# Weight tiles kept in DRAM as bf16 after their first load, and the norms at the job joints in other slots

## The edit

1. **Copies.** A tile that is loaded for the first time is also written back: in slot "first use", SP waits until the tile has landed and stores it as bf16 in a DRAM tensor (`k1_in`, `k2_in`, `k1_out`, `k2_out`, `k_kv`, `k_q`, `k_cx`, `k_gb`, `k_mo`), 83 stores in all. All later loads of that weight read the copy and do not cast. First loads are those of job 0 (chunks 11 to 21 and all `out` tiles of f1), job 1 (chunks 0 to 10 of f1), job 3 (all of f2) and half 0 (the mixer). `xk`, `xv`, `xqT`, `xoR`, `kq` and `vo` are left as they were. A load that overwrites a tile that is being kept waits for that store too.
2. **Norms of the joints.** `FN j+1 q` gets slots of its own for load, square, scaling and transpose. Counted from the end of job j, in the middle joints: (-34, -26, -23, -16), (-22, -17, -14, -13), (-13, -10, -8, -7) and (-7, -2, 1, 2), where they were (-22, -19, -17, -16), (-18, -15, -13, -12), (-13, -10, -8, -7) and (-9, -6, -4, -3). Job 0's end and job 6's have lists of their own.
3. **Spread transposes.** The two transposes of a pair stand in neighbouring slots, with a unit between them, in `FN`, `N1` and `N2`.
4. **Sums.** `ssA` and `ssC` are put in bank 7 and no longer take a turn in the pool `x`.

```diff
+def kept_at(key):
+    if key[0] in ("xk", "xv", "xqT", "xoR") or key[1] in ("kq", "vo"):
+        return None
+    if key[1] in ("in", "out"):
+        st = JOBS[key[0]][0]
+        j = 3 if st == "f2" else 1 if key[1] == "in" and key[2] < FH else 0
+        return (j, *key[1:])
+    return (0, *key[1:])
...
-            at = [end - 21, end - 17, end - 13, end - 9] if j == 0 else \
-                 [end - 19, end - 15, end - 8, end - 5] if j == 6 else [end - 19, end - 15, end - 10, end - 6]
...
+            first = [(-36, -28, -25, -18), (-24, -19, -17, -16), (-16, -13, -11, -10), (-11, -8, -6, -5)]
+            mid = [(-34, -26, -23, -16), (-22, -17, -14, -13), (-13, -10, -8, -7), (-7, -2, 1, 2)]
+            last = [(-34, -26, -23, -16), (-22, -17, -14, -13), (-13, -10, -8, -7), (-13, -6, -4, -3)]
+            for q, (load, sq, scaled, transposed) in enumerate(first if j == 0 else last if j == 6 else mid):
...
+                    put(end + load, "xload", nk, i)
+                    put(end + sq + i, "sq", nk, i)
+                    put(end + scaled, "xn", nk, i)
+                    put(end + transposed + i, "T", nk, i)
+                put(end + sq + 1, "newton", nk)
...
-                put(2 * q - 3, "T", ("N1", H, q), i)
+                put(2 * q - 3 + i, "T", ("N1", H, q), i)
...
-            b = open_bank(key, "x")
+            b = open_bank(key, 7)
...
-            for s in seen.need(*[("tileread", k) for k in under],
+            for s in seen.need(*[("tileread", k) for k in under], *[("kept", k) for k in under if is_kept(k)],
+                               ("kept", kept(key)) if kept(key) is not None and kept(key) != key else None,
...
+        def keep(key, stored):
+            t = views[key]
+            for s in seen.need(("tile", key)):
+                e.wait_ge(*s)
+            e.dma_start(out=placed(key, True).rearrange("p (k n) -> p k n", n=t.shape[2]), in_=t[:, :, :]).then_inc(
+                *stored.tick(("kept", key)))
...
         for k in range(NS):
+            for pair in keeps[k]:
+                keep(*pair)
             for step in steps[k]:
```

More of the change, by code:

```diff
@@ L261, in plan @@
             put(b + 60, "gF", ("FN", j + 1))
[L262 to L273 removed]
+            first = [(-36, -28, -25, -18), (-24, -19, -17, -16), (-16, -13, -11, -10), (-11, -8, -6, -5)]
+            mid = [(-34, -26, -23, -16), (-22, -17, -14, -13), (-13, -10, -8, -7), (-7, -2, 1, 2)]
+            last = [(-34, -26, -23, -16), (-22, -17, -14, -13), (-13, -10, -8, -7), (-13, -6, -4, -3)]
+            for q, (load, sq, scaled, transposed) in enumerate(first if j == 0 else last if j == 6 else mid):
+                nk = ("FN", j + 1, q)
+                for i in range(2):
+                    if not (j == 6 and q >= 2):
+                        put(end + load, "xload", nk, i)
[3 more added lines that the diff above has]
+                put(end + sq + 1, "newton", nk)
     b1 = base[1]
@@ L277, in plan @@
     put(b1 - 14, "gM", (0, "mix"))
-    norm(("N1", 0, 0), b1 - 6, b1 - 6, b1 - 5, b1 - 4)
-    norm(("NH",), b1 - 5, b1 - 5, b1 - 4, b1 - 3, 1)
-    norm(("N1", 0, 1), b1 - 3, b1 - 3, b1 - 2, b1 - 1)
+    for i in range(2):
+        put(b1 - 6, "sq", ("N1", 0, 0), i)
+        put(b1 - 4, "xn", ("N1", 0, 0), i)
+        put(b1 - 3 + i, "T", ("N1", 0, 0), i)
+        put(b1 - 3, "sq", ("N1", 0, 1), i)
+    put(b1 - 6, "newton", ("N1", 0, 0))
+    norm(("NH",), b1 - 5, b1 - 5, b1 - 3, b1 - 1, 1)
+    put(b1 - 3, "newton", ("N1", 0, 1))
+    for i in range(2):
+        put(b1 - 2, "xn", ("N1", 0, 1), i)
+        put(b1 + i, "T", ("N1", 0, 1), i)
     for H in range(8):
@@ L351, in plan_half @@
             put(55 + 2 * q, "xn", ("N2", H, q), i)
-            put(57 + 2 * q, "T", ("N2", H, q), i)
+            put(57 + 2 * q + i, "T", ("N2", H, q), i)
     if H < 7:
@@ L523, in build_program @@
     s_tab = [sig(f"table_stored{i}", 16) for i in range(2)]
+    s_kept = [[sig(f"{n}_tile_kept{i}", 16) for i in range(8)] for n in ("ffn", "mix")]
     s_prod = [sig(f"product_stored{i}", 16) for i in range(2)]
@@ L1495, in tile_src, with kept, placed, is_kept @@
             return {"xk": wxk_d, "xv": wxv_d, "xqT": wxq_d, "xoR": wxo_d}[key[0]].ap()[key[1] * 128:(key[1] + 1) * 128, :]
+        if key[1] in ("kq", "vo"):
+            return {"kq": kq_d, "vo": vo_d}[key[1]].ap()[key[2] * 128:(key[2] + 1) * 128, :]
+        return placed(key, kept(key) is not None and kept(key) != key)
+    def kept(key):
+        first = kept_at(key)
+        return first if first is not None and key[0] >= first[0] else None
+    def placed(key, copy):
         if key[1] == "in":
-            return win_d[JOBS[key[0]][0]].ap()[key[2] * 128:(key[2] + 1) * 128, :]
+            st = JOBS[key[0]][0]
+            return (kept_d[st, "in"] if copy else win_d[st]).ap()[key[2] * 128:(key[2] + 1) * 128, :]
         if key[1] == "out":
             j, _, fh, n, p = key
[L1500 to L1508, removed]
+            st, i = JOBS[j][0], fh * 2 + n
+            return (kept_d[st, "out"] if copy else wout_d[st]).ap()[i * 128:(i + 1) * 128, 2048 * p:min(2048 * p + 2048, 5632)]
+        d = kept_d[key[1]] if copy else {"kv": wkv_d, "q": wq_d, "cx": wcx_d, "gb": wgb_d, "mo": wmo_d}[key[1]]
+        i = 0 if key[1] == "kv" else key[2] * 2 + key[3] if key[1] == "mo" else key[2]
+        return d.ap()[i * 128:(i + 1) * 128, :]
+    def is_kept(key):
+        return kept_at(key) == key
     def tile_loads():
@@ L1653, in load_tables @@
                     e.dma_start(out=sinT[p, 0:128], in_=sin_d.ap()[0:32, 1024:1152]).then_inc(*s_csh.tick(("csh",)))
+        keeps = [[] for _ in range(NS)]
+        for n, ring in enumerate((tF, tM)):
+            for key, _, _ in ring.order:
+                if is_kept(key):
+                    keeps[ring.of[key]["from"]].append((key, s_kept[n][ring.of[key]["i"] % 8]))
+        def keep(key, stored):
[4 more added lines that the diff above has]
+                *stored.tick(("kept", key)))
         load_hF(0, 0)
```

11 lines of the change are left out of this document (10 added, 1 removed).

## What the kernel has to compute

```
h = x + 0.5 * swiglu(rms_norm(x, g_ffn1), w_ffn1_in, w_ffn1_out)      # 1024 -> 2 x 2816 -> 1024
u = rms_norm(h, g_mix);  proj = u @ w_mix_in                          # q | k | v | B | C | xc
h = h + concat(rms_norm(attn), rms_norm(conv)) @ w_mix_out            # window 128, 8 q heads, 2 kv heads; conv of 3 taps
h = h + memory_cross_attention(rms_norm(h), rms_norm(mem))            # 4 heads, 256 memory tokens
h = h + 0.5 * swiglu(rms_norm(h, g_ffn2), w_ffn2_in, w_ffn2_out)
out = rms_norm(h, g_final)
```

## Baseline

| | |
|---|---|
| median of 3 runs | 2817.64 us (2815.94 to 3003.24) |
| the profiled execution | 2844.49 us, of which the span of its slowest core is 2842.9 us |
| spans of cores 0 to 7 | 2826.1, 2842.9, 2814.1, 2799.4, 2811.6, 2793.2, 2811.8, 2792.3 us |
| mean granted TensorE clock of cores 0 to 7 | 0.976, 0.974, 0.986, 0.988, 0.987, 0.989, 0.986, 0.990 |
| PE, DVE, ACT, POOL busy | 2693.0, 1552.0, 875.4, 363.5 us |
| HBM read, written | 535.45 MB, 55.71 MB |

### Its profile

How to read it: one execution, slowest core, us unless ns; L and a number is a source line. 1 busy time by engine, 2 the same in 40 slices (tenths; PEclk the granted TensorE clock), 3 DMA queues, 4 the chain that set the end, 5 groups by cost and what they waited for, 6 DMA issues and landing times.

```text
span 2842.9 us, 45496 instructions; the slowest of 8 cores (2792.3 to 2842.9 us)
## 1 busy us (share of the span) xinstructions
PE 2693.0 (95%) x15326; PEld 1373.0 (48%) x15326; DVE 1552.0 (55%) x2942; ACT 875.4 (31%) x1996; POOL 363.5 (13%) x677
## 2 busy tenths in 40 slices
PE   6999899999999999999979999999999989999997
PEld 3554344554455445544544455445544544465443
DVE  4543456546664675466537754665476546654434
ACT  3222323223332343223424322333133422343111
POOL 2100110111111111101111111111111110111000
PEclk9999888999999999999989999999999999999999
DMA  9766766574767556755567747576755694545753
GB/s 191 126 124 124 174 124 142 113 163 97 167 167 175 102 122 163 180 120 113 127 151 156 160 110 159 109 171 167 166 92 116 148 217 106 119 106 116 165 89 85
DMA packets 118386, 392.57 MB, mean 138 GB/s; under 512 B 13712, under 2 KB 19472, under 8 KB 118160
## 3 DMA queue, kind: packets, MB, share of 16 engines
q0 software_dynamic: 68288, 235.14, 46.4%
q1 hardware_dynamic: 49872, 154.50, 15.9%
HBM read 535.45 MB, written 55.71 MB: 208 GB/s over the span
## 4 chain that ended last, share of the span: by engine, by line
PE 82%; DMA 8%; DVE 4%; issue 3%; ACT 1%; POOL 0%; DVEq 0%; SPq 0%; ACTq 0%; POOLq 0%
PE ps L653 78%; DMA h<-hM 3%; DVE xn L1190 2%; DMA xst<-x 2%; PE ps L696 1%; DMA xst<-h 1%; DMA hM<-h 1%; DVE hF L1199 1%; PE ps L811 1%; DMA vo<-stage 1%; DMA hF<-x 1%; PE ps L848 1%; PE ps L837 1%; ACT junk L989 1%; PE ps L825 1%
## 5 line engine op out<-in xcount | busy, mean ns | idle before, releaser
L653 PE MATMUL ps<-uF,wt 128*128 128x512 bf16 x5632 | 1298.2, 384 | 4.3 <-DVE sg L1162 3.3
L653 PEld LDWEIGHTS ps<-uF,wt 128*128 128x128 bf16 x5632 | 551.4, 99 | 652.8 <-issue 67.1
L653 PE MATMUL ps<-wt,act 128*128 128x512 bf16 x2816 | 646.1, 386 | 0.5 <-DVE sg L1162 0.5
L968 ACT ACTIVATE sg<-ps 128x512 f32<-128x512 f32 (+1 forms) x374 | 216.4, 579 | 927.9 <-PE ps L653 837.1
L653 PEld LDWEIGHTS ps<-wt,act 128*128 128x128 bf16 x2816 | 277.4, 99 | 331.3 <-issue 31.5
L1162 DVE SCALAR_TENSOR_TENSOR sg<-sg,ps 128x512 f32<-128x512 f32 (+1 forms) x374 | 247.0, 660 | 269.3 <-ACT sg L968 268.0
L1177 DVE SCALAR_TENSOR_TENSOR hF<-ps,hF 128x512 f32<-128x512 f32 x256 | 176.8, 691 | 350.5 <-PE ps L653 331.9
L1170 DVE TENSOR_TENSOR act<-sg,ps 128x512 bf16<-128x512 f32 x352 | 242.0, 687 | 135.2 <-PE ps L653 117.2
L653 PE MATMUL ps<-uM,wt 128*128 128x512 bf16 x1088 | 263.7, 386 | 15.3 <-DVE mx L1468 11.7
L653 PE MATMUL ps<-wt,mixT 128*128 128x256 bf16 (+1 forms) x1536 | 244.2, 308 | 3.3 <-ACT uF L1002 2.6
L1542 POOL DMA_DIRECT2D wt<-w_ffn_in x176 | 95.3, 546 | 915.3 <-PE ps L653 649.3
(11 more groups left out here) (167 smaller groups left out, 2047.0 us busy)
## 6 DMA issues: line engine op xcount, KB each, us to landing
wt<-w_ffn_in POOLq DMA_DIRECT2D x176, 512.0 KB, 7.5
wt<-w_ffn_out POOLq DMA_DIRECT2D x64, 512.0 KB, 6.3
hF<-x SPq DMA_DIRECT2D x32, 512.0 KB, 7.0
h<-hF SPq DMA_DIRECT2D x32, 512.0 KB, 7.7
wt<-w_cx POOLq DMA_DIRECT2D x32, 512.0 KB, 7.9
hM<-h SPq DMA_DIRECT2D x32, 512.0 KB, 9.8
wt<-w_mo POOLq DMA_DIRECT2D x32, 512.0 KB, 7.8
wt<-kq POOLq DMA_DIRECT2D x32, 512.0 KB, 5.3
```

Source lines behind the costliest of these rows:

```text
L653: m = e.matmul(out, lhsT=a, rhs=b, start=i == 0, stop=i == len(pairs) - 1)
L968: e.activation(out=t[:, 0:n], in_=ps[:, B.of(unit), 0:n], func=AF.Tanh, scale=0.5).then_inc(*act_gate.tick(("sg", unit)))
```

## Measured

New time over old: 0.969, so faster.

The changed kernel is faster: its time over that of the kernel before is 0.969, interval [0.9662, 0.9718], about 2730 us against 2817.5, so 87 us less where 74 were forecast. A second set of runs of the same kernel, beside the experiments, gave a median of 2729.67 us and 0.9692 [0.9678, 0.9707].

What follows compares the result with a forecast made beforehand. PE's work, its idle time and a low clock were taken to bound the kernel. Terms -38.5 - 12.5 - 11 - 3 - 18 + 4 + 5 = -74 took 2817.6 to 2743 us, range 2720 to 2780.

Steps and rivals of the forecast that it cites:

- Joints: Joints between jobs: new FFN norm slots remove PE's waits before transposes, -38.5 us, with 3 us left at joint 3-4.
- N1: Norms ahead of halves 1, 3, 5, 7: waits shrink as weight loads get lighter, -12.5 us, though half 3 gets +3.6.
- the 9 us: Half 3: a weight load waits for a copy's store and delays the root; N1 waits 9 us in place of 5.4.
- Sums: PE's wait of `gb` and `mo` for a bank that ssA or ssC used goes: -11 us, -6 if `av` waits.
- Clock: Most of twelve half-clock stretches behind PE's waits lose their cause: -18 us, -10 if half of the waits stay.
- Costs: Stores in job 0's queue, +4 us, and squares and scalings moved among other work, +5 us; each 0 to 12.
- The term for the stores: Job 0: copies ahead of the stores of `vo`, and their share of a busy stretch, cost +4 us (0 to 12).
- Single waits: Other single waits of PE between transposes, 0.5 us each, go: -3 us.
- (a): Transfers don't set N1, and the order on SP and POOL gives back more: 2778 us, or 2761; chance 0.20.
- (d): Copies do nothing and the slots do all: 2743 + 12 = 2755 us; within the forecast's chance of 0.68.
- (c): Loads over kept tiles wait for their stores and PE for weights: slower than before; chance 0.04.
- (b): The stretch at clock 0.81 comes into the median runs, since PE pauses less: 2772 us; chance 0.06.

Runs made afterwards that it cites:

- the last run: Changed kernel with copy stores moved early or late, cos and sin loads and q = 1 squares earlier, plus `junk` in its own 2 KB: 2715.71 us, 0.9639.

## Afterwards

### Why the prediction was right in size, and where its terms were off

**What bounds the kernel.** Held: PE's work, its idle time and the clock account for the whole change, and no weight tile became a wait.

**Joints: -38.5 forecast, -31.6 measured.** Joint 3-4 went as worked out, with 0.5 us left in place of 3. The step that failed is "At joint 0-1 the pairs q = 1 and 2 get 7 slots between scaling and transpose where there were 5; 9.4 us goes": 4.7 us stayed on core 1. I had priced what shares the DMA engines with the loads at joint 3-4 and not here. The loads of q = 2 took 12.3 and 14.9 us to land. Without copies they took 10.0 and 11.5 (1.8 us of waits left), with the stores behind them 10.7 and 12.1 (but a wait of 3.2 us came at q = 3), and with the cos and sin loads moved ahead as well 7.5 and 8.1 (none left). So the stores and the cos and sin loads both have a part; no run moves the latter alone. Another 3.5 us stayed at joints 2-3 and 5-6, where transposes wait for a bank that holds a block of `mo` (the row for `hM`); most of it went when the square of q = 1 moved one slot ahead.

**N1: -12.5 forecast, -20.1 measured.** Halves 1, 5 and 7 were left with 0.9, 0.6 and 0.6 us where I left 1, 1 and 3: the argument by transfers held, its size was small. The row that I cited for a full queue is of the stretch behind the wait of half 5; in the 20 us up to 1758 us, with the store and the load in flight, the DMA share was 1.01, so what I read from it stands. At half 3 the chain was right in each link: the store behind the loads of `hM`, POOL held by it, the wait moved from q = 1 to q = 0. The mis-sized term is the 9 us: it was 4.7 on core 1 (7.3, 8.2 and 5.8 on cores 0, 2 and 3). The store took 10.5 us to land where I took 8. But SP left its wait for `hM` 9.9 us ahead of the transpose's turn (1121.4 against 1131.35) and no longer 2.7 us ahead (1187.7 against 1190.4 on core 1 before), because the stores of `hM` land sooner.

**Sums: -11 forecast, -11.2 measured** in waits. Undoing it costs 17 us: waits for `uF` grow with it, by 1.9 us in the row shown and 2.8 us ahead of `AT`.

**Clock: -18 forecast, -25.8 measured.** Transposes and units that ran longer than the median of their kind took some 40 us extra on core 6 before and 17 on core 1 after, 6 of these in the first 40 us. Behind the start three stretches at a low granted clock are left, behind the waits at 231, 310 and 1136 us; the first, of 4.80 us, has a mean of 0.64, the last two, in the columns of the earlier trace rows, are at 0.50 (1.2 GHz):

```profile
309.90:312.50 2.60, 2.60 (x13) 1.50 (x14) 1.63 (x2) 1.01 (x1) 0.00 (x0) 0.50 0.86 170
1136.10:1140.00 3.90, 3.90 (x16) 1.98 (x17) 3.49 (x4) 1.01 (x1) 1.47 (x3) 0.50 1.09 160
```

I had kept 10 us of slow work and 11.3 us is left in the three, so the step holds, though two of the places are others (I had named joint 3-4 and an attention wait). The size was off: the -18 was made from core 1's stretches before; on core 6, with which the account compares, such work shrank by some 23 us, and some 3 us of PE's busy time I haven't traced.

**Costs: +9 forecast.** The 4 us at `vo` didn't come: 3.20 us before that unit where 3.34 stood. The 5 us for displaced work came as 6.8 at `mo` and `AT`. My signal, "a new wait of PE for ACT or DVE behind a square, above 10 us in total", reads 6.8 by the account (the row for `uF` grew from 4.2 to 8.7): under the bound, and the mechanism it names is the one that the last run showed. The term for the stores, 4 us with 12 as its end, was too small: by themselves they cost 16 us when loads cast. It was hidden in the net, as the copies' saving was larger too. The 0.5 us for an issue of SP were read off rows of POOL; SP's stores of `w_ffn_in` tiles took 0.46 us at the median, so nothing hangs on it.

**Single waits: -3 forecast.** Their row, with the start, moved by -8.2 us, of which 1 is the start. The spread transposes took more of them than I had counted.

**The sum.** Part of its closeness is luck: 7 us too much at the joints and 7.6 too little at N1 cancel. The 16.5 us by which the span fell further than forecast are the clock's 7.8, the single waits' 5.2 and the 4.3 at `vo` that never came, less smaller ones.

**Other signals.** HBM read 389.69 MB and written 97.12 are as stated. q0's share is 33.7%, not below 33: a MB on q0 takes 0.337 x 2721.3 / 235.14 = 3.90 us where it took 5.61.

**Rivals.** (a) gives 2778 or 2761 and is out of the interval; (d), 2755, is refuted by the run without copies; its +12 is not what (a)'s terms give (8.5 or 17.5), but 2751 and 2760 are out of the interval too. (c) exists in small: POOL waits for stores of copies in 8 places for 67.2 us in all, and at half 3 besides, but PE feels only half 3 and, by some 0.5 us, joint 0-1, where the root of q = 1 came at 287.26 though its squares were done at 286.7. (b) did not come: the four cores of die 0 had a granted clock of 0.994 to 0.996 over the whole execution, with PE 96 to 97% busy. The Trainium skill (TensorE: Matmul & The Clock Gate, Part 1: The HAM clock gate) says that a die goes to 13/16 once three of its cores run dense matmuls; this trace doesn't agree with that as a rule for this kernel.

Taken away one at a time the four parts are worth 22, 19, 17 and 15 us, 73 of the 87: copies and slots overlap, as each cures part of the waits of the other.

### What to carry to other kernels

A lighter transfer pays where a norm or a spill shares its queue, not where its own consumer waits; find the store and load chain that ends in a wait, and price the copies by that. Then place every new store so that no load that someone waits for lands behind it, at each joint and not only at the one you looked at first; with the loads of cos and sin moved too, that was worth 13 us here. And before you move a step to free an engine, look for what else it waits on; a scratch tile that shares memory with a live one ties it to a place in the program.

### What the runs showed of the hardware

Loads from the bf16 copies shorten their neighbours as much as themselves: a casting load of a `w_ffn_in` tile (0.5 MB as stored) took 7.4 us at the median before, one that reads the copy 4.4 after, and beside them a load of `hM` fell from 9.5 to 6.0 and a store from 6.6 to 3.6. With the stores added and all loads still casting, the two took 9.6 and 5.2 us, so it is the casting loads that weighed. They also read twice the bytes (HBM read fell from 535 to 390 MB), and no run parts the cast from the bytes. A store of a `w_ffn_in` copy took 10.7 us at the median, and those of `w_q`, in half 0, 35.5.
